# Depthwise convolution of 31 taps: banded block-diagonal matmuls over transposed blocks in place of diagonal taps

## The edit

Positions and blocks of 32 are swapped: `z` is put with one zero half block ahead (16 elements), and VectorE transposes it in 32x32 squares to `zT`, so that a partition is one of 32 positions in a block for each of four groups of 32 channels, and the free dimension holds channel and block. A channel's convolution over 128 blocks is then two matmuls of 128 columns, with a 128x128 matrix of four 32x32 bands on the diagonal: one matrix for the taps that fall into the same block, one for those in the following block. The bands come from DRAM (`w_cv`, built ahead on the host from the taps), and GpSimd copies them into zeroed matrices. VectorE adds the bias on the way out of PSUM (`yT`), and transposes back to `yb`, which SyncE stores per tile. The convolution of a chunk now runs one chunk behind its projections. The load of `wgA` moves to the next stage, and `iot` into the first one.

```diff
+    w_cv_d = din("w_cv", [128, 8, 64, 32]).ap()
+    cvb_d = din("cvb", [128, 256]).ap()
...
-            z = [sb(st, "z%d" % i, [128, S_LEN + 30], BF16) for i in range(2)]
+            NB = 129
+            z = sb(st, "z", [128, 32 * NB], BF16)
+            zT = [sb(st, "zT%d" % i, [128, 32, 130], BF16) for i in range(2)]
...
-            dg = [sb(st, "dg%d" % i, [128, 31, 128], BF16) for i in range(2)]
+            cw = sb(st, "cw", [128, 64, 32], BF16)
+            band = [sb(st, "band%d" % i, [128, 64, 128], BF16) for i in range(2)]
+            cvb = sb(st, "cvb", [128, 256], F32)
...
-            yb = [sb(st, "yb%d" % i, [128, S_LEN], BF16) for i in range(2)]
-            TAPS = 24
-            REST = 31 - TAPS
+            yT = [sb(st, "yT%d" % i, [128, 32, 128], BF16) for i in range(2)]
+            yb = [sb(st, "yb%d" % i, [128, 512], BF16) for i in range(4)]
...
             def conv_pool(e):
+                for b in range(2):
+                    e.memset(band[b][:], 0.0).then_inc(cv_zero, 1)
                 for c in range(8):
...
+                    if c >= 1:
+                        e.wait_ge(cv_band, 4 * c)
+                    e.dma_start(out=cw[:], in_=w_cv_d[:, c]).then_inc(cv_cw, 16)
...
-                        for h in range(2):
-                            e.dma_start(out=wgA[:, 4 * h:4 * h + 4], in_=w_gA_d[:, 4 * h:4 * h + 4]).then_inc(wgA_in, 16)
...
+                    e.wait_ge(cv_cw, 16 * (c + 1))
+                    e.wait_ge(cv_zero, 2)
+                    if c >= 2:
+                        e.wait_ge(cv_y, 8 * (c - 1))
+                    for g in range(4):
+                        q = slice(32 * g, 32 * g + 32)
+                        e.tensor_copy(out=band[b][q, :, q], in_=cw[q, :, :]).then_inc(cv_band, 1)
...
             def conv_pe(e):
-                for c in range(8):
+                for c in range(9):
...
-                            mm(e, bank(4 + m % 3),
-                               [(dg[b][:, k, :], z[b][:, t * 512 + k: t * 512 + k + 512]) for k in range(TAPS)]).then_inc(cv_taps, 1)
+                            if t == 0:
+                                e.wait_ge(cv_band, 4 * c)
+                                e.wait_ge(cv_zT, 8 * c)
+                            if m >= 3:
+                                e.wait_ge(cv_yT, m - 2)
+                            for k in range(4):
+                                ch = 4 * t + k
+                                dst = ps[:, (4 + m % 3) * 512 + 128 * k: (4 + m % 3) * 512 + 128 * k + 128]
+                                e.matmul(dst, lhsT=band[o][:, 2 * ch, :], rhs=zT[o][:, ch, 0:128], start=True, stop=False)
+                                ins = e.matmul(dst, lhsT=band[o][:, 2 * ch + 1, :], rhs=zT[o][:, ch, 1:129],
+                                               start=False, stop=True)
+                            ins.then_inc(cv_y, 1)
...
             def conv_act(e):
...
-                            e.activation(out=yb[b][:, tok(t)], in_=bank(4 + m % 3), func=AF.Identity,
-                                         bias=vcol(V_CB + c)).then_inc(cv_yb, 1)
...
             def conv_dve(e):
...
-                    tt(e, dg[b][:], cap(ident[:, 0:1], [[0, 31], [1, 128]]),
-                       cap(vcol(V_CW + c * 31), [[1, 31], [0, 128]]), ALU.mult).then_inc(cv_dg, 1)
...
-                            for k in range(REST):
-                                if k:
-                                    e.wait_ge(cv_sum, REST * m + k)
-                                kk = TAPS + k
-                                stt(e, bank(4 + m % 3), z[b][:, t * 512 + kk: t * 512 + kk + 512],
-                                    vcol(V_CW + c * 31 + kk), bank(4 + m % 3), ALU.mult, ALU.add).then_inc(cv_sum, 1)
+                            tt(e, z[:, 16 + t * 512: 16 + (t + 1) * 512], bank(n % 2), sg[n % 2][:],
+                               ALU.mult).then_inc(cv_z, 1)
+                        if 1 <= c < 9:
+                            m = n - 8
+                            e.wait_ge(cv_y, m + 1)
+                            if t == 0 and m >= 16:
+                                e.wait_ge(cv_yb, m - 8)
+                            tt(e, yT[1 - b][:, 4 * t: 4 * t + 4, :],
+                               cap(ps[:, (4 + m % 3) * 512: (4 + m % 3) * 512 + 1], [[128, 4], [1, 128]]),
+                               cap(cvb[:, 32 * (c - 1) + 4 * t: 32 * (c - 1) + 4 * t + 1], [[1, 4], [0, 128]]),
+                               ALU.add).then_inc(cv_yT, 1)
+                        if c < 8:
+                            nb = 17 if t == 7 else 16
...
+                            e.wait_ge(cv_z, n + 1)
+                            e.transpose(cap(zT[b][:, 0, 16 * t: 16 * t + 1], [[1, nb], [130, 32]]),
+                                        z[:, 512 * t: 512 * t + 32 * nb]).then_inc(cv_zT, 1)
+                        if c >= 2:
+                            m = n - 16
...
+                            e.transpose(yb[m % 4][:],
+                                        cap(yT[b][:, 0, 16 * t: 16 * t + 1], [[1, 16], [128, 32]])).then_inc(cv_yb, 1)
...
             def conv_sp(e):
...
+                for m in range(64):
+                    c, t = m // 8, m % 8
+                    e.wait_ge(cv_yb, m + 1)
+                    e.dma_start(out=y_scr.ap()[c * 128:(c + 1) * 128, tok(t)], in_=yb[m % 4][:]).then_inc(cv_out[m % 4], 16)
```

More of the change, by code:

```diff
@@ L113, in build @@
         neghalf = sb(top, "neghalf", [128, 1], F32)
-        iot = sb(top, "iot", [128, 448], I32)
         DW = sb(top, "DW", [128, 448], F32)
@@ L127, in build @@
             xt = [sb(st, "xt%d" % i, [128, D], F32) for i in range(4)]
+            iot = sb(st, "iot", [128, 448], I32)
             junk = sb(st, "junk", [128, D], BF16)
@@ L232, in build @@
         wco = sb(stW1, "wco", [128, 8, 1024], BF16)
-        wgA = sb(stW1, "wgA", [128, 8, 1024], BF16)
         wv = sb(stW1, "wv", [128, 8, 1536], BF16)
@@ L238, in build @@
         with ExitStack() as st:
-            z = [sb(st, "z%d" % i, [128, S_LEN + 30], BF16) for i in range(2)]
+            NB = 129
+            z = sb(st, "z", [128, 32 * NB], BF16)
+            zT = [sb(st, "zT%d" % i, [128, 32, 130], BF16) for i in range(2)]
             wa = [sb(st, "wa%d" % i, [128, 8, 128], BF16) for i in range(2)]
             wg = [sb(st, "wg%d" % i, [128, 8, 128], BF16) for i in range(2)]
-            dg = [sb(st, "dg%d" % i, [128, 31, 128], BF16) for i in range(2)]
+            cw = sb(st, "cw", [128, 64, 32], BF16)
+            band = [sb(st, "band%d" % i, [128, 64, 128], BF16) for i in range(2)]
+            cvb = sb(st, "cvb", [128, 256], F32)
             sg = [sb(st, "sg%d" % i, [128, 512], F32) for i in range(2)]
-            yb = [sb(st, "yb%d" % i, [128, S_LEN], BF16) for i in range(2)]
-            TAPS = 24
-            REST = 31 - TAPS
+            yT = [sb(st, "yT%d" % i, [128, 32, 128], BF16) for i in range(2)]
+            yb = [sb(st, "yb%d" % i, [128, 512], BF16) for i in range(4)]
             cv_wa = sems("cv_wa", 2)
             cv_wg = sems("cv_wg", 2)
+            cv_cw = sem("cv_cw")
+            cv_bias = sem("cv_bias")
             cv_pad = sem("cv_pad")
-            cv_dg = sem("cv_dg")
+            cv_zero = sem("cv_zero")
+            cv_band = sem("cv_band")
             cv_a = sem("cv_a")
@@ L254, in build @@
             cv_z = sem("cv_z")
-            cv_taps = sem("cv_taps")
-            cv_sum = sem("cv_sum")
+            cv_zT = sem("cv_zT")
+            cv_y = sem("cv_y")
+            cv_yT = sem("cv_yT")
             cv_yb = sem("cv_yb")
-            cv_out = sems("cv_out", 2)
+            cv_out = sems("cv_out", 4)
             def conv_pool(e):
+                for b in range(2):
+                    e.memset(band[b][:], 0.0).then_inc(cv_zero, 1)
                 for c in range(8):
@@ L275, in conv_pool @@
                             e.dma_start(out=wv[:, 2 * h:2 * h + 2], in_=w_v_d[:, 2 * h:2 * h + 2]).then_inc(wv_in, 16)
+                    e.wait_ge(cv_cw, 16 * (c + 1))
[5 more added lines that the diff above has]
+                        e.tensor_copy(out=band[b][q, :, q], in_=cw[q, :, :]).then_inc(cv_band, 1)
             def conv_pe(e):
-                for c in range(8):
+                for c in range(9):
                     b = c % 2
[L280 to L285, removed]
+                    if c < 8:
+                        e.wait_ge(cv_wa[b], 16 * (c // 2 + 1))
+                        e.wait_ge(cv_wg[b], 16 * (c // 2 + 1))
+                    for t in range(8):
+                        n = 8 * c + t
+                        if c < 8:
                             if n >= 2:
@@ L291, in conv_pe @@
                             mm(e, bank(2 + n % 2), [(wg[b][:, kc, :], uT[:, kc, tok(t)]) for kc in range(8)]).then_inc(cv_g, 1)
-                        if step >= 2:
-                            t = step - 2
-                            m = 8 * c + t
+                        if c >= 1:
```

(79 more changed lines are left out.)

## The computation

```python
def depthwise_conv(x, w, b):            # w: (31, channels), centred
    k = w.shape[0]
    c = x.shape[-1]
    y = lax.conv_general_dilated(
        x, w[:, None, :].astype(x.dtype), window_strides=(1,),
        padding=[(k // 2, k // 2)], dimension_numbers=('NWC', 'WIO', 'NWC'),
        feature_group_count=c)
    return y + b.astype(x.dtype)
...
    u = rms_norm(h, norm_mix_g[l])
    proj = u @ w_in[l]
    conv_a, conv_gate, q, k, v, gate_logits = jnp.split(proj, split_idx, axis=-1)

    z = conv_a * jax.nn.sigmoid(conv_gate)
    z = depthwise_conv(z, conv_dw_w[l], conv_dw_b[l])
    z = jax.nn.silu(layer_norm(z, conv_ln_g[l], conv_ln_b[l]))
    conv_out = z @ w_conv_out[l]
```

## The kernel as it stood

| | us |
|---|---|
| median of 3 executions | 3441.87 |
| fastest and slowest of them | 3440.64, 3590.65 |
| the profiled execution | 3441.1 |
| its span on the slowest core | 3439.4 |
| TensorE matmuls busy | 3086.9 (90%) |
| VectorE busy | 1755.7 (51%) |
| ScalarE busy | 1003.1 (29%) |
| GpSimd busy | 397.7 (12%) |
| mean granted clock of TensorE, slowest core | 0.916 of full speed |

### Profiler output for the unedited kernel

The page is one execution under the profiler, slowest core; times in us unless marked ns, Lnnn a source line. Parts: engine busy times, 40 slices in busy tenths (PEclk is TensorE's granted clock), DMA queues, the critical chain, the costliest instruction groups (busy, mean ns, idle before and its releaser), DMA issues. The chain is left out here.

```text
span 3439.4 us, 45170 instructions; the slowest of 8 cores (3418.6 to 3439.4 us)
## 1 busy us (share of the span) xinstructions
PE 3086.9 (90%) x14824; PEld 1388.7 (40%) x14824; DVE 1755.7 (51%) x2562; ACT 1003.1 (29%) x1682; POOL 397.7 (12%) x301
## 2 busy tenths in 40 slices
PE   3999999979999798989898479979999999998999
PEld 2444444434444344343433234434444444443444
DVE  5666666642222144756555524456666666663222
ACT  5111111123333233636454522212222222221111
POOL 4000000053524200000000023320000000000000
PEclk9999999989999888677687589999999999999999
DMA  6312000021211221121121065435111111124553
GB/s 204 58 36 56 19 19 19 13 82 48 87 55 64 49 34 24 37 32 38 20 31 25 20 168 168 155 116 104 37 50 44 39 55 38 45 73 149 190 178 132
DMA packets 203008, 241.39 MB, mean 70 GB/s; under 512 B 108448, under 2 KB 159776, under 8 KB 197408
## 3 DMA queue, kind: packets, MB, share of 16 engines
q1 hardware_dynamic: 187088, 198.13, 18.8%
q0 software_dynamic: 15696, 40.38, 7.1%
HBM read 188.47 MB, written 90.37 MB: 81 GB/s over the span
## 5 line engine op out<-in xcount | busy, mean ns | idle before, releaser
L43 DVE SCALAR_TENSOR_TENSOR ps<-t_z,t_vecs,ps 128x512 f32<-128x512 bf16 x448 | 336.6, 754 | 97.4 <-PE ps L34 57.3
L34 PE MATMUL ps<-t_uT,t_wua 128*128 128x512 bf16 x1408 | 335.6, 382 | 12.0 <-DMA t_wuv<-w_uv 7.3
L34 PE MATMUL ps<-t_z,t_dg 128*128 128x512 bf16 x1536 | 340.0, 379 | 0.0
L34 PE MATMUL ps<-t_uT,t_wuv 128*128 128x512 bf16 x1408 | 333.3, 380 | 0.0
L34 PE MATMUL ps<-t_wd,t_actt 128*128 128x512 bf16 x1408 | 305.8, 380 | 13.7 <-DMA t_actt<-act_scr 13.7
L819 ACT ACTIVATE t_pT<-ps 128x512 bf16<-128x512 f32 (+1 forms) x404 | 225.9, 573 | 155.3 <-PE ps L716 153.8
L1285 ACT ACTIVATE t_sa<-ps,t_vecs 128x512 f32<-128x512 f32 x176 | 120.9, 687 | 426.4 <-DVE ps L43 426.4
L1307 DVE CAST t_uv<-ps 128x512 bf16<-128x512 f32 x176 | 122.2, 695 | 221.7 <-PE ps L34 221.7
L34 PEld LDWEIGHTS ps<-t_z,t_dg 128*128 128x128 bf16 x1536 | 149.1, 97 | 183.0 <-issue 1.9
L34 PEld LDWEIGHTS ps<-t_wd,t_actt 128*128 128x128 bf16 x1408 | 138.1, 98 | 181.4 <-issue 16.5
L34 PEld LDWEIGHTS ps<-t_uT,t_wua 128*128 128x128 bf16 x1408 | 138.1, 98 | 180.2 <-issue 20.1
(11 more groups left out here) (129 smaller groups left out, 4107.4 us busy)
## 6 DMA issues: line engine op xcount, KB each, us to landing
t_xt<-x SPq DMA_DIRECT2D x64, 512.0 KB, 4.7
act_scr<-t_ab SPq DMA_DIRECT2D x22, 1024.0 KB, 3.9
t_actt<-act_scr SPq DMA_DIRECT2D x14, 1408.0 KB, 11.3
h_scr<-t_hT SPq DMA_DIRECT2D x32, 512.0 KB, 5.0
t_ht<-h_scr SPq DMA_DIRECT2D x32, 512.0 KB, 3.9
out<-t_ot SPq DMA_DIRECT2D x32, 512.0 KB, 3.2
v_scr<-t_vt SPq DMA_DIRECT2D x32, 390.0 KB, 2.5
y_scr<-t_yb SPq DMA_DIRECT2D x8, 1024.0 KB, 4.1
```

What stands on the lines that cost most here:

```text
L34: ins = e.matmul(out, lhsT=l, rhs=r, start=(i == 0), stop=(i == last))
L43: return e.scalar_tensor_tensor(out=out, in0=in0, scalar=scalar, in1=in1, op0=op0, op1=op1)
```

## A guess before measuring

The prediction took TensorE to bound the stage before and after. Tap matmuls -343, banded matmuls +52, waits -32, stage end +10 give -313 us, 3442 to 3129; a few more for contention make 3135 us, range 3095 to 3200.

## Measured

Change in run time: -9.1%.

The change makes the kernel faster: the ratio of after to before is 0.9092, with a 95% interval of 0.9065 to 0.9118. The profiled execution took 3129.11 us, against 3441.1 us before: 312 us less. The forecast was 3135 us. (In some executions the cores of one die run at a lower clock whatever the kernel; those are left out of every comparison here, which is why the plain median of 3276 us over all runs of after is not used.)

What follows compares the result with a forecast made beforehand.

Steps and rivals of the forecast that it cites:

- TensorE bounds the stage before: Convolution stage before the change: TensorE sets the time, 609.3 us from first projection matmul to its idle before the next stage.
- follow behind: Stage before the change: VectorE, at 336.6 us of tap additions plus z, comes after TensorE and does not bound.
- The removed matmuls, 343 us: TensorE in the convolution stage: 1536 tap matmuls at 0.223 us each go, 343 us off.
- the old waits: TensorE's waits for VectorE's z, once per chunk behind the diagonal build: nearly all go, 37 us off.
- the new waits: TensorE's waits in the stage after the change: 5 us back on.
- The banded matmuls, 52 us: TensorE after the change: 512 added matmuls of 128 columns, priced from transposes of that size at 40 to 65 us, say 52.
- TensorE stays the bound, with 5 us of waits: Stage after the change: a tile takes TensorE 4.4 us against VectorE's 2.8, so TensorE still bounds; 5 us of waits return.
- the room that was named: VectorE's two 32x32 transposes per tile: priced at 693 ns each if like a plain pass, with room for 1.5 us each.
- The end of the stage, 10 us: Last chunk: VectorE's passes and the output copy lie open, some 10 us more before the next stage.
- The start of the stage: Stage opening: no term for a later start; GpSimd's band copies were said to have a whole chunk of time.

## Afterwards

### Why the prediction was right, and which of its terms were not

The forecast was 3135 us (3095 to 3200) and the kernel took 3129 us: right in direction and size. The main cause of the 312 us is that two works which stood behind each other were both removed: TensorE's 24 diagonal matmuls a tile, which set the pace at 8.64 us a tile, and VectorE's seven additions a tile, whose loop through ScalarE's bias and sigmoid and back ran at 7.88 us a tile. In the kernel before, leaving out the additions alone moved the next stage 63 us ahead, cutting the tap matmuls from 24 to 2 alone 66 us, and both at once 352 us (3090 us, ratio 0.8976). The change moved the next stage 307 us ahead. The 45 us in between are its own price: against the kernel with both works left out, its projections start 14 us later, the stretch to the last matmul is 22 us longer, and the idle time before the next stage 9 us longer.

**That TensorE bounds the stage before: right, but only just.** The prediction let VectorE "follow behind", by its 336.6 us of additions plus z. In a whole tile TensorE took 8.64 us and VectorE's loop 7.88. By busy time VectorE seemed to have some 200 us of slack. It had little: with the tap matmuls cut from 24 to 2, the kernel still took 3374 us. The loop over the two in-order engines took 7.88 us, though VectorE's own passes in it take only 6.6, since each engine waits in it for the other. It did no harm, because the change removed both works.

**The removed matmuls, 343 us: right.** Between two tiles' projections the 24 tap matmuls took 5.19 us, 332 us for 64 tiles; the rest is mostly the lower clock behind the seven old waits, where eight projection matmuls took 3.5 instead of 1.9 us, which the mean price of 0.223 us spreads over all matmuls. The stretch from the first projection to the last matmul of the convolution shrank from 609.3 to 286 us. The prediction's terms for it were 343 us off for the tap matmuls, 52 on for the banded ones, 37 off for the old waits and 5 on for new ones. They gave 609.3 - 323 = 286 us too, but by luck: the banded matmuls were put some 20 us too high and the new waits 19 us too low, and the two errors cancel.

**The banded matmuls, 52 us: too much.** Eight of them fill 0.45 us at the full clock: 0.056 us each and 29 us for 512. At the start of the last chunk, where the granted clock was 0.50 from 378.08 to 382.50 us, the trace shows 0.107 us between starts, twice as much, as at 1.2 instead of 2.4 GHz; with some 60 matmuls at that distance all 512 come to about 32 us. The price had come from transposes of the same size whose busy time was divided by their count (0.078 and 0.126 us). Those come in bursts of eight, so the busy time holds the way of the last one through the pipeline. A burst fills 0.61 us in the cheaper group and 1.01 us in the dearer one, whose matmuls started at the distance of the lower clock, though the profile prints a grant of 1.00 for that stretch. What a matmul costs within a dense row is the distance between starts. The Trainium skill, "TensorE: Matmul & The Clock Gate", section "Wait — 56ns, not 53.3ns?", gives 55.6 ns from start to start of back-to-back matmuls of 128 columns at the full clock and 106.7 ns at half; this trace agrees, with 0.056 and 0.107 us.

**That TensorE stays the bound, with 5 us of waits: the step that failed.** The prediction set 2.8 us a tile of VectorE against 4.4 of TensorE: the transposes as a plain pass, 693 ns each, with room for 1.5 us each. From start to start the one into the scattered layout takes 2.01 us and the one back 1.01, together 3.02 and so just the room that was named; the product and the bias add take 1.2 us instead of 1.4. VectorE needs 4.2 us a tile, which would still fit under 4.4. It became the bound because TensorE's tile, too, was priced too high: 3.91 us, with the banded matmuls at 0.45 instead of 0.8 us. TensorE then waits about 1 us at the first two chunk edges, 2.7 to 2.8 at the next five and 6.3 at the last; with 2.3 us for the bias adds that makes 24.4 us. Leaving out half of the banded matmuls gained nothing (next stage at 409.7 instead of 410.2 us, 3133 to 3142 us in all), which shows that VectorE sets the pace. That the sum held is luck: the two tiles happen to differ by only 0.3 us.

**The scattered write is what makes the transpose dear.** With the transpose's output laid out contiguously, it took 0.70 instead of 2.40 us; but the banded matmuls, now reading with a step of 64 bytes, went from 0.056 to 0.215 us each, and the kernel took 3183 us. The Trainium skill, "SBUF — State Buffer", section "Door 1: The DMA port swizzle", says that consecutive accesses within one 16-byte line run at full speed and that each step to another line is penalized. Both measurements agree with it in direction; no run here has a step between 2 (contiguous) and 64 bytes, so none shows where the price sets in.

**The end of the stage, 10 us: about 3.** The idle time before the next stage grew from 20.2 to 23.0 us. The prediction added VectorE's open passes and took nothing off. Behind the last banded matmul (387.24 us) VectorE's passes go on until 398.9 us, 11.7 us; but before the change its last additions and ScalarE's bias passes stood open there as well, for 8.1 us behind the last tap matmul, and leaving the additions out shortened that idle time from 20.2 to 12.1 us.

**The start of the stage: a term that was missing.** GpSimd zeroes two matrices of 8192 columns, 13.8 us, ahead of the first weight loads on the same in-order queue, and the first projection starts at 101.3 instead of 87.9 us. With the loads issued ahead of the zeroing it started at 89.3 us, the next stage 12 us earlier, and the kernel took 3120 us. The prediction had judged GpSimd's work by whether a chunk leaves time for it, and had not asked what stood behind it when the stage opens.

### What to carry to other kernels

Before pricing the removal of work on the bounding engine, follow the second engine's loop once around through the timeline, with the passes on other engines that it waits for: that period, not its busy time, says where the gain will stop. When a layout is turned for a faster matmul, price the step on both sides, for whoever writes it and for whoever reads it, per tile, and put it on the engine whose tile then stays the shorter. And look at what an in-order queue executes before the first load of a stage.

### What the runs showed of the hardware that was not expected

- A 128-column matmul that reads bf16 with a step of 64 bytes takes 0.215 us from start to start, as long as one of 512 contiguous columns (1.89 us are recorded for eight of those, started 1.73 us before the next eight, 0.216 us each); contiguous it takes 0.056 us.
- VectorE's 32x32 transpose of 128x512 bf16 took 0.70 us with input and output contiguous, 1.08 us with an input step of 256 bytes, and 2.40 us with an output step of 260 bytes: scattered writing cost far more than scattered reading.
- After 2.7 to 2.8 us of idle time at a chunk edge TensorE's clock fell to its lower level (1.2 GHz) for the first matmuls of some chunks, and not of others: the granted clock was 1.00 in the chunk from 238.11 us and 0.95 in the one from 272.29 us, both begun after a wait of 2.75 to 2.79 us. So equal waits cost different amounts, here 1.8 us of the chunk.
